# Sparse-attention values, turns and memory attention moved onto shared ticks of a hybrid attention layer

### What does this kernel compute?

```python
x: (1, 1024, 2048) fp32; mem: (1, 256, 2048) fp32
hn = rms_norm(x, g_norm)
aq, ak, av, bq, bk, bv, iq, ik, iw, cq, gate = split(hn @ w_in)     # w_in 2048 x 5700
# A: 16 heads of 64, 2 kv heads; a chunk of 64 queries reads its own chunk and the two before
oa = softmax(aq @ ak.T / 8 + bias, with a learned sink in the sum) @ av
# B: 4 heads of 128; an indexer scores all keys, the 256 best admissible ones are kept
idx = top_k(sum_h iw[h] * relu(iq[h] @ ik.T), 256)
ob = softmax(bq @ bk[idx].T / sqrt(128) + bias) @ bv[idx]
# C: 4 heads of 128 against 256 memory tokens
mk, mv = split(rms_norm(mem, g_mem) @ w_mem_kv)
oc = softmax(cq @ mk.T / sqrt(128)) @ mv
y = concat[oa, ob, oc] * silu(gate)
out = rms_norm(x + y @ w_out, g_final)
```

### Which lines change?

The tables of ticks are rewritten so that full fp32 steps fall on 17 ticks instead of 35. The values of sparse head h run at the tick at which head h+1 is turned, and its output is turned at the next head's values. All eight turns of a head run at one tick, four into bank 6 (copied by ScalarE) and four into bank 4 (copied by VectorE one tick later). Memory logits of all four heads run at one tick into banks 0 and 1, and their turns at one tick through banks 6 and 4. The turned outputs go through bank 5 instead of the second half of bank 7, and the turn of the memory queries also uses bank 5. Some window-attention steps move by one tick so that they share one with a turn. VectorE divides and gates one tick after the values. The number of matmuls and their sizes are unchanged.

```diff
--- before.py
+++ after.py
@@ -80,27 +80,29 @@
 
 PAIRS = AH // 2
 A_L_AT = [T_3B + 1 + 2 * j for j in range(PAIRS)]
-A_T_AT = [T_3B + 3 + 2 * j for j in range(PAIRS - 1)] + [T_MK + 2]
+A_T_AT = [T_3B + 3 + 2 * j for j in range(PAIRS - 1)] + [T_MK + 3]
 GOES = PAIRS // 2
 A_G_AT = [T_3B + 4 + 4 * g for g in range(GOES - 1)] + [T_MK + 1]
-A_V_AT = [T_3B + 6 + 4 * g for g in range(GOES - 1)] + [T_MK + 4]
+A_V_AT = [T_3B + 7 + 4 * g for g in range(GOES - 1)] + [T_MK + 5]
 A_P_AT = [t + 1 for t in A_V_AT]
 A_Y_AT = [t + 2 for t in A_V_AT]
 B_L_AT = [T_MK + 2 + 6 * h for h in range(BH)]
-B_T_AT = [[t + 3, t + 4] for t in B_L_AT]
-B_V_AT = [t + 6 for t in B_L_AT]
-B_Y_AT = [t + 8 for t in B_L_AT]
-C_L_AT = [T_MK + 24, T_MK + 26]
-C_T_AT = [T_MK + 28, T_MK + 30]
+B_T_AT = [t + 3 for t in B_L_AT]
+C_L_AT, C_T_AT = T_MK + 23, T_MK + 30
 C_V_AT = [T_OUT + 2, T_OUT + 6]
-C_Y_AT = [T_OUT + 4, T_OUT + 8]
+C_G_AT = [t + 1 for t in C_V_AT]
+C_Y_AT = [T_OUT + 6, T_OUT + 9]
+B_V_AT = B_T_AT[1:] + [C_T_AT]
+B_G_AT = [t + 1 for t in B_V_AT]
+B_Y_AT = B_V_AT[1:] + [C_V_AT[0]]
+C_L_BANK, C_T_BANK = (0, 1), (6, 4)
 SCORE_AT = [T_AK + 3, T_AK + 4, T_AK + 5, T_AK + 6]
 CHOOSE_AT = [T_3A + STEP * s + i for s in range(KT) for i in (0, 3)][:-1] + [T_3B + 1]
 CHOSEN_AT, BIAS_AT = T_3B + 3, [T_3B + 9, T_3B + 10, T_3B + 12, T_MK]
 KZ_AT, KZ_SPLIT_AT = T_3A + 2, T_3B - 2
 BK_SPLIT_AT = [T_3B + 8, T_3B + 12, T_MK + 4, T_MK + 13]
 BQ_SPLIT_AT = T_3B + 10
-BQ_AT, CQ_AT = T_3B + 2, T_MK + 8
+BQ_AT, CQ_AT = T_3B + 3, T_MK + 5
 MEM_AT = T_3B + 11
 SHIFTS = 8
 TA_AT = [[T_3A + STEP * 8 + 4 * q + 2 for q in range(SHIFTS)], [T_3B + q // 2 for q in range(SHIFTS)]]
...
@@ -910,16 +912,16 @@
                         y_high(12 + 2 * c)
                         y_high(13 + 2 * c)
                 for h in range(BH):
-                    if n == B_T_AT[h][0]:
+                    if n == B_T_AT[h]:
                         act.wait_ge(s.b_turned, 2 * h + 1)
                         if h >= 2:
                             act.wait_ge(s.b_out, h - 1)
                         act.activation(PTB[:, h % 2, 0:512], bank[6], ACT.Copy).then_inc(s.b_copied, 1)
-                for c in range(2):
-                    if n == C_T_AT[c]:
+                if n == C_T_AT:
+                    act.wait_ge(s.a_out, GOES)
+                    for c in range(2):
                         act.wait_ge(s.c_turned, c + 1)
-                        act.wait_ge(s.a_out, GOES)
-                        act.activation(PT[:, c, :], bank[6], ACT.Copy).then_inc(s.c_copied, 1)
+                        act.activation(PT[:, c, :], bank[C_T_BANK[c]], ACT.Copy).then_inc(s.c_copied, 1)
                 for j in range(PAIRS):
                     if n == A_L_AT[j]:
                         act.wait_ge(s.a_neg, j + 1)
...
@@ -933,12 +935,12 @@
                         v, i = SB[:, h % 2, :], AH + h
                         act.activation(v, v, ACT.Exp, bias=neg[:, i:i + 1], accum_out=den[:, i:i + 1]).then_inc(s.b_probs, 1)
                 for c in range(2):
-                    if n == C_L_AT[c]:
+                    if n == C_L_AT + 1:
                         act.wait_ge(s.c_neg, c + 1)
                         act.wait_ge(s.a_turned, PAIRS)
                         for e in range(2):
                             i = AH + BH + 2 * c + e
-                            last = act.activation(SA[:, c, e, 0:NMEM], bank[4 + c][:, NMEM * e:NMEM * e + NMEM], ACT.Exp,
+                            last = act.activation(SA[:, c, e, 0:NMEM], bank[C_L_BANK[c]][:, NMEM * e:NMEM * e + NMEM], ACT.Exp,
                                                   bias=neg[:, i:i + 1], accum_out=den[:, i:i + 1])
                         last.then_inc(s.c_probs, 1)
                 for i in range(EARLY):
...
@@ -1225,7 +1227,7 @@
                     chosen()
                 if n == CQ_AT:
                     dve.wait_ge(s.cq_turned, 1)
-                    dve.tensor_copy(cqT[:, :, :].rearrange("p a b -> p (a b)"), bank[6]).then_inc(s.cqT_ready, 1)
+                    dve.tensor_copy(cqT[:, :, :].rearrange("p a b -> p (a b)"), bank[5]).then_inc(s.cqT_ready, 1)
                 if n in (T_MV - 1, T_MV):
 
                     for h in (0, 1) if n < T_MV else (2, 3):
...
@@ -1247,7 +1249,7 @@
                         dve.wait_ge(s.a_probs, 2 * g + 2)
                         dve.reciprocal(rec[:, heads], den[:, heads]).then_inc(s.a_rec, 1)
                 for h in range(BH):
-                    if n == B_V_AT[h]:
+                    if n == B_G_AT[h]:
                         i = AH + h
                         dve.wait_ge(s.b_probs, h + 1)
                         dve.reciprocal(rec[:, i:i + 1], den[:, i:i + 1]).then_inc(s.b_rec, 1)
...
@@ -1259,7 +1261,7 @@
                         carry()
                         gated(8 + h, slice(0, P), bank[7][:, 0:P], i, True)
                 for c in range(2):
-                    if n == C_V_AT[c]:
+                    if n == C_G_AT[c]:
                         i = AH + BH + 2 * c
                         dve.wait_ge(s.c_probs, c + 1)
                         dve.reciprocal(rec[:, i:i + 2], den[:, i:i + 2]).then_inc(s.c_rec, 1)
...
@@ -1270,9 +1272,11 @@
                         for e in range(2):
                             gated(12 + 2 * c + e, slice(0, P), bank[7][:, P * e:P * e + P], i + e, True)
                 for h in range(BH):
-                    if n == B_T_AT[h][1]:
+                    if n == B_T_AT[h] + 1:
                         dve.wait_ge(s.b_turned, 2 * h + 2)
-                        dve.tensor_copy(PTB[:, h % 2, 512:1024], bank[6]).then_inc(s.b_copied2, 1)
+                        if h >= 2:
+                            dve.wait_ge(s.b_out, h - 1)
+                        dve.tensor_copy(PTB[:, h % 2, 512:1024], bank[4]).then_inc(s.b_copied2, 1)
                 for j in range(PAIRS):
                     if n == A_L_AT[j]:
                         if j >= 2:
...
@@ -1297,10 +1301,10 @@
                            .then_inc(s.b_smax, 1)
                         negated(i, 1, s.b_smax, h + 1, s.b_neg)
                 for c in range(2):
-                    if n == C_L_AT[c]:
+                    if n == C_L_AT + 1:
                         i = AH + BH + 2 * c
                         dve.wait_ge(s.c_logits, c + 1)
-                        dve.tensor_reduce(mx[:, i:i + 2], chunks(bank[4 + c], 2), AX.X, ALU.max).then_inc(s.c_smax, 1)
+                        dve.tensor_reduce(mx[:, i:i + 2], chunks(bank[C_L_BANK[c]], 2), AX.X, ALU.max).then_inc(s.c_smax, 1)
                         negated(i, 2, s.c_smax, c + 1, s.c_neg)
 
                 for i in range(EARLY):
...
@@ -1559,9 +1563,13 @@
                     turn(bank[7], [bcq[:, 0, P * i:P * i + P] for i in range(4)], s.q_turned)
                 for h in range(BH):
                     if n == B_Y_AT[h]:
+                        pe.wait_ge(s.b_smax, min(h + 3, BH))
+                        if h >= 1:
+                            pe.wait_ge(s.y_low, PAIRS + h)
                         y_turn(8 + h)
                 for c in range(2):
                     if n == C_Y_AT[c]:
+                        pe.wait_ge(s.y_low, 12 + 2 * c)
                         y_turn(12 + 2 * c, 2)
                 for g in range(GOES):
                     if n == A_V_AT[g]:
...
@@ -1586,9 +1594,6 @@
                         pe.wait_ge(s.b_copied2, h + 1)
                         if h == 0:
                             pe.wait_ge(s.ya_made, GOES)
-                        else:
-                            pe.wait_ge(s.y_low, PAIRS + h)
-                        if h == 0:
                             pe.wait_ge(s.bv_evA, 4)
                             pe.wait_ge(s.bv_evD, 4)
                         for b in range(NB):
...
@@ -1599,15 +1604,14 @@
                     if n == C_V_AT[c]:
                         pe.wait_ge(s.c_copied, c + 1)
                         pe.wait_ge(s.mv_ready, 2)
-                        pe.wait_ge(s.y_low, 12 + 2 * c)
                         for e in range(2):
                             for b in range(2):
                                 last = pe.matmul(bank[7][:, P * e:P * e + P], PT[:, c, P * (2 * e + b):P * (2 * e + b) + P],
                                                  mv[:, b, P * (2 * c + e):P * (2 * c + e) + P], start=b == 0, stop=b == 1)
                         last.then_inc(s.c_out, 1)
                 if n == CQ_AT:
-                    pe.wait_ge(s.b_copied2, 1)
-                    turn(bank[6], [bcq[:, 1, P * i:P * i + P] for i in range(4)], s.cq_turned)
+                    pe.wait_ge(s.b_smax, 1)
+                    turn(bank[5], [bcq[:, 1, P * i:P * i + P] for i in range(4)], s.cq_turned)
                 for j in range(PAIRS):
                     if n == A_T_AT[j]:
                         pe.wait_ge(s.a_probs, j + 1)
...
@@ -1617,27 +1621,19 @@
                             pe.wait_ge(s.a_copied, j)
```

(45 more changed lines are left out.)

### Where does the old version spend its time?

How to read it: one execution, slowest core, us unless ns; L and a number is a source line. 1 busy time by engine, 2 the same in 40 slices (tenths; PEclk the granted TensorE clock), 3 DMA queues, 4 the chain that set the end, 5 groups by cost and what they waited for, 6 DMA issues and landing times.

```text
span 445.7 us, 6318 instructions; the slowest of 8 cores (442.9 to 445.7 us)
## 1 busy us (share of the span) xinstructions
PE 435.0 (98%) x2252; PEld 365.4 (82%) x2252; DVE 336.9 (76%) x617; ACT 273.0 (61%) x414; POOL 94.3 (21%) x51
## 2 busy tenths in 40 slices
PE   8999999999999999999999999999999999999992
PEld 8788888888888878888888888778899988888872
DVE  2597756364379999999999996567976565588994
ACT  4747738363377566666666577658763445577772
POOL 0000000003504656665565531021010000000000
PEclk9999999999999999999999999999999999999997
DMA  7579964534159999999999966986098527999903
GB/s 200 141 232 254 230 156 162 188 98 118 47 185 267 290 288 329 317 286 291 293 273 305 300 197 182 231 219 210 0 265 256 143 72 235 328 344 332 326 37 96
DMA packets 36923, 97.23 MB, mean 218 GB/s; under 512 B 4572, under 2 KB 7644, under 8 KB 36892
## 3 DMA queue, kind: packets, MB, share of 16 engines
q1 hardware_dynamic: 32924, 89.88, 65.2%
q10 hardware_dynamic: 3968, 6.95, 6.5%
HBM read 94.97 MB, written 1.58 MB: 217 GB/s over the span
## 4 chain that ended last, share of the span: by engine, by line
PE 77%; DVE 10%; DMA 4%; ACT 4%; issue 3%; POOL 1%; SPq 0%; ACTq 0%; DVEq 0%; POOLq 0%
PE bank L1381 21%; PE bank L1385 20%; PE bank L1383 20%; DVE w_lo L1012 5%; PE bank L1451 3%; PE bank L1542 2%; DMA x_gained<-x_turned 2%; PE bank L1595 2%; PE bank L1497 2%; PE bank L1498 2%; PE bank L1499 2%; DMA w_raw<-w_stream 1%; ACT w_hi L680 1%; DVE W L1139 1%; DVE memT_lo L1334 1%
## 5 line engine op out<-in xcount | busy, mean ns | idle before, releaser
L680 ACT ACTIVATE w_hi<-w_raw 128x512 fp32r<-128x512 f32 (+2 forms) x124 | 101.3, 822 | 55.8 <-PE bank L1385 33.6
L1012 DVE TENSOR_TENSOR w_lo<-w_raw,w_hi 128x512 fp32r<-128x512 f32 (+2 forms) x102 | 92.1, 914 | 37.0 <-ACT w_hi L680 36.7
L1381 PE MATMUL bank<-w_hi,hn_hi 128*128 128x512 f32 (+2 forms) x304 | 104.8, 379 | 0.2 <-POOL w_lo L622 0.2
L1385 PE MATMUL bank<-w_hi,hn_lo 128*128 128x512 f32 (+2 forms) x304 | 103.0, 373 | 0.0
L1383 PE MATMUL bank<-w_lo,hn_hi 128*128 128x512 f32 (+2 forms) x304 | 103.0, 373 | 0.0
L1381 PEld LDWEIGHTS bank<-w_hi,hn_hi 128*128 128x128 f32 x304 | 56.9, 188 | 11.4 <-POOL w_lo L622 0.9
L1385 PEld LDWEIGHTS bank<-w_hi,hn_lo 128*128 128x128 f32 x304 | 57.2, 188 | 10.3
L1383 PEld LDWEIGHTS bank<-w_lo,hn_hi 128*128 128x128 f32 x304 | 57.2, 188 | 9.8
L622 POOL TENSOR_TENSOR w_lo<-w_raw,w_hi 128x1024 fp32r<-128x1024 f32 (+1 forms) x22 | 51.9, 2360 | 60.8 <-DVE w_lo L1012 33.1
L1381 PE MATMUL bank<-hn_hi,w_hi 128*128 128x512 f32 x124 | 39.5, 392 | 0.3 <-DVE hn_lo L986 0.3
L1385 PE MATMUL bank<-hn_hi,w_lo 128*128 128x512 f32 x124 | 39.2, 390 | 0.0
(11 more groups left out here) (227 smaller groups left out, 725.4 us busy)
## 6 DMA issues: line engine op xcount, KB each, us to landing
w_raw<-w_stream SPq DMA_DIRECT2D x57, 512.0 KB, 6.0
w_raw<-w_stream SPq DMA_DIRECT2D x64, 256.0 KB, 5.0
x_gained<-x_turned SPq DMA_DIRECT2D x15, 512.0 KB, 6.9
w_raw_own<-w_stream SPq DMA_DIRECT2D x14, 512.0 KB, 6.2
w_raw_out<-w_stream SPq DMA_DIRECT2D x12, 512.0 KB, 6.8
w_raw_early<-w_stream SPq DMA_DIRECT2D x9, 512.0 KB, 6.9
w_raw_early<-w_stream SPq DMA_DIRECT2D x16, 256.0 KB, 6.8
w_raw_idx<-w_stream SPq DMA_DIRECT2D x5, 512.0 KB, 5.6
```

The costliest lines, as they stand in the source:

```text
L680: act.activation(w_hi[:, n % NW, 0:w], raw, ACT.Copy).then_inc(s.w_high, 1)
L1012: dve.tensor_tensor(dst, raw, hi.bitcast(F32), ALU.subtract).then_inc(s.w_low_dve, 1)
L1381: pe.matmul(d, hi, r, start=start, stop=False, skip_group_check=mixed)
L1385: last = pe.matmul(d, lo, r, start=False, stop=stop, skip_group_check=mixed)
```

### How long did it take before?

| what | before |
|---|---|
| time, median of 3 runs | 449.68 us (448.1 to 450.21) |
| time of the profiled execution | 447.52 us |
| its span, slowest core | 445.7 us (all cores 442.9 to 445.7) |
| granted TensorE clock, by core | 0.994 to 0.996 |
| TensorE busy over the span | 435.0 us (98%) |
| VectorE, ScalarE, GpSimd busy | 336.9, 273.0, 94.3 us |
| TensorE busy in 264.9 to 291 us | 26.10 of 26.10 us |
| in 291 to 331 us | 39.67 of 40.00 us |
| in 331 to 392 us | 61.00 of 61.00 us, in five windows |
| in 401 to 430 us | 28.88 of 29.00 us |

### What was expected?

The prediction took TensorE to bound the kernel where the change acts. Borders saved (0.2 us, at most 1.4) and relief off TensorE (idle of 0.09 us included) were put at 0.7 us gained: 449.0 us, range 446.7 to 451.3 us.

### Faster or slower?

New time over old: 1.005, so close to no change.

| what | before | after |
|---|---|---|
| time, median of 20 runs | 450.07 us | 452.58 us |
| ratio | | 1.005, 95% interval 1.0035 to 1.0064 |
| profiled execution: time, span of the slowest core | 447.52, 445.7 us | 451.85, 450.0 us |
| TensorE busy over the span | 435.0 us (98%) | 435.7 us (97%) |

The kernel became slower by 0.5%, 2.3 us by the ratio, where no change was forecast.

What follows compares the result with a forecast made beforehand.

Steps and rivals of the forecast that it cites:

- TensorE bounds the kernel where the change acts: TensorE, from 331 to 392 us and around the memory steps: busy 61.00 of 61.00 and 8.91 of 9.00 us.
- A border between fp32r and full fp32 costs 0.013 us, at most 0.08: On TensorE, entering and leaving full fp32 steps: 18 groups fewer were put at 0.2 us gained, at most 1.4 us.
- The longer slack takes waits from VectorE, and later memory gating may spare idle; in sum 0.7 us gained: Off TensorE: longer slack between turns, copies and values relieves VectorE; later memory gating may spare 0.09 us of TensorE idle.
- The strongest way to slower: each of five crowded ticks holds TensorE for 0.6 us, 452.7 us: In T_MK and T_MV, joined steps wait for the latest producer: 3 us added; slower by over 0.5% had chance 0.16.
- the sum: Whole kernel: borders saved plus relief off TensorE, 0.7 us gained, 449.0 us; within 0.5% had chance 0.57.

### Why was the prediction wrong?

**The main cause.** The change made the kernel 0.5% slower (1.005, interval 1.0035 to 1.0064) since three full fp32 steps came to stand at ticks (one weight tile's product each) where ScalarE or VectorE is late for them, or is made late by them for a weight tile. These two engines do the softmax, copies and gates of attention and also prepare TensorE's weight tiles, ScalarE the high part and VectorE the low part. TensorE, which had next to no idle time, got three new waits of 1.3, 0.9 and 0.6 us, and lost one of 0.3 us. The stretch that holds all of the changed work, from the first product of T_3B (values of the sparse heads) over T_MK and T_MV (memory keys and values) to the end of T_OUT (the output product), took 173.40 us instead of 170.96. With three small moves that leave all 17 groups of full fp32 steps, the stretch took 170.75 us and the whole kernel 0.998 of the time before (0.9956 to 1.0005).

**"TensorE bounds the kernel where the change acts."** Right: TensorE's new waits, 2.8 us less the old 0.3, account for the 2.44 us of the stretch, restarts and the small gain below aside.

**"A border between fp32r and full fp32 costs 0.013 us, at most 0.08."** Right near its low end. It can be read alone in T_3B, where four groups went and no wait came: 56.25 us before, 56.17 after the change and 56.14 with the three moves, so 0.02 to 0.03 us each. The 0.21 us that the whole stretch was shorter with the three waits removed are not borders alone. T_MK and T_MV together did not get shorter (67.26 us before, 67.33 with the three moves), though 13 groups and a turn of 0.12 us left them; 0.07 us of that is the old wait for the window exps, which grew from 0.33 to 0.4 us, and the rest is not shown. T_OUT took 0.16 us less though that turn moved into it, which is 0.28 us for one group gone, and it has another cause, named in the next step. The Trainium skill, Perfetto Trace Analysis, section "Tensor Engine Instruction (MATMUL, LD_WEIGHTS)", says that TensorE can pull weight loads ahead of matmuls in flight. The trace agrees that loads run beside matmuls: from 331 to 345 us before the change, loads took 13.57 us and matmuls all 14.00. That this is why borders are cheap is not shown.

**"The longer slack takes waits from VectorE, and later memory gating may spare idle; in sum 0.7 us gained."** This step failed. It looked only at the engines that consume the grouped steps, took more distance in ticks for more slack, and put the cost in the queues at nothing. But the tables of ticks also place the softmax, copies and gates in the queues of ScalarE and VectorE, which prepare TensorE's weights as well. Only the part on idle came true: the turn of the first pair of memory outputs, which had come too early for VectorE's gate before (it started 0.49 us after the matmul before it instead of 0.23), has another tick of distance now, and this accounts for nearly all of the 0.28 us in T_OUT. Against it stand three waits:

- *Memory logits together (1.3 us).* All four maxima, then all four exps, fell on one tick, and ScalarE's queue held them ahead of a weight tile's high part. ScalarE stood 2.75 us for the maxima, spent 1.8 us on the exps, and began the high part at 380.86. With the exps later, the same high part began 1.36 us after the one before it, which would be 377.03 here, almost 4 us earlier. TensorE went through the tiles it had in store and stood 1.26 us. With maxima and exps one and two ticks later the stretch was 1.56 us shorter, the restart included; with the exps alone later the wait went as well. So it is ScalarE's order, neither VectorE's load nor the long group of matmuls.
- *Last window turn one tick later (0.9 us, at most 0.3 us net).* ScalarE's copy of that turn slipped behind the first sparse head's exp, which waits for VectorE. The turn's values then waited for the copy. With the turn alone put back one tick, the copy was in time, but TensorE waited 0.4 to 0.5 us for the window exps instead, and the stretch was only 0 to 0.3 us shorter.
- *Memory outputs (0.6 us).* VectorE gates the second pair one tick later than before, behind another weight low part of 1.23 us. The distance from gate to turn stayed two ticks, and the gate ended after TensorE had come to the turn. With the turn one tick later the stretch was 0.79 us shorter.

The Trainium skill, Perfetto Trace Analysis, in the same section, calls ScalarE's and VectorE's queues strictly first in, first out. The trace agrees: the high part that was free to run at about 377.0 began at 380.86, behind an exp that stood for 2.75 us.

**"The strongest way to slower: each of five crowded ticks holds TensorE for 0.6 us, 452.7 us."** The size is close to the 452.58 us measured, and that is luck. Only one crowded tick was held by a producer (T_MK+5, 0.9 us). The largest loss came five ticks behind the most crowded one, through the weight tiles. This rival, that a joined step waits for a late producer, was nearer to what happened than the sum, which left it out.

Moved back one by one, the three waits gave 1.56, 0.79 and 0 to 0.3 us, together 2.35 to 2.65 us; all three moves at once gave 2.65. Less the 0.21 us by which the stretch then stayed under that of the kernel before, that is the 2.44 us lost. What the grouping would bring with no wait left at all was not tried.

### What carries over to other kernels?

When steps are grouped on a saturated engine, follow each step's helpers in the queues of the other engines: for every helper that waits, ask which weight tile or copy stands behind it, and when the saturated engine needs that. Price a border from the rows before grouping to save it: here 18 groups fewer left the kernel 0.2 us at best, and one misplaced softmax cost 1.6 us. Where such a group is wanted all the same, put its softmax behind the next weight tile in the queue; here the group itself then cost TensorE no wait.

### What did the runs show of the hardware?

Going between fp32r and full fp32 matmuls, and back, costs TensorE 0.02 to 0.03 us where it can be read alone (four groups fewer in T_3B, 56.25 us before and 56.14 to 56.17 after), at a granted clock of 1.00. After a wait, TensorE's first products lose a little more than the wait: the tick with 1.26 us of idle was 1.43 us longer (2.79 against 1.36), and 1.56 us came back in all when the wait was removed. The group of 4.5 us on one tick, with VectorE idle for 4.98 us and ScalarE for 3.0 us around it, led to no wait of TensorE once ScalarE's order was right, since the tiles in store carried TensorE on.
